# An expert mixer whose gathered rows are dotted, weighted and added in groups of four instead of eight

### What is the reference?

```python
def one_block(args):
    xb, eb, gb = args          # normed tokens, chosen experts, softmax gates
    ue = u[eb]
    ve = v[eb]
    act = jax.nn.gelu(jnp.einsum('bthkd,btd->bthk', ue, xb))
    return jnp.einsum('bthk,bthkd->btd', gb * act, ve)
# h = h + PEER(rms_norm(h));  y = rms_norm(h)
```

### What was edited?

The groups become fifteen of 4 rows, then 2, 1 and 1. The conditions that place the searches of pairs 2 and 3, the gates and their inverses are rewritten so that they stand after the same rows (the search of pair 2 after row 7, and so on); the inverses stand after row 27 and row 35 instead of row 31 and row 39. What a row costs in dots, diagonals and matmuls is the same; seven more gelu and seven more weight instructions are issued, each over 4 columns instead of 8.

```diff
-GROUPS = [(a, a + PART) for a in range(0, ROWS - PART, PART)]
-GROUPS += [(ROWS - 8, ROWS - 4), (ROWS - 4, ROWS - 2), (ROWS - 2, ROWS - 1), (ROWS - 1, ROWS)]
+GROUP = 4
+GROUPS = [(a, a + GROUP) for a in range(0, ROWS - GROUP, GROUP)]
+GROUPS += [(ROWS - 4, ROWS - 2), (ROWS - 2, ROWS - 1), (ROWS - 1, ROWS)]
...
@@ TensorE
             for n in range(len(GROUPS)):
                 add_rows(n)
-                if n < 2:
-                    search(n + 2)
+                if n in (1, 3):
+                    search(n // 2 + 2)
...
@@ ScalarE
             for n in range(len(GROUPS)):
-                if n in (2, 3):
-                    gate_of(n)
+                if n in (4, 6):
+                    gate_of(n // 2)
                 gelu_of(n)
                 diag_of(n)
-                if n < 2:
-                    take_query(n + 2)
+                if n in (1, 3):
+                    take_query(n // 2 + 2)
...
@@ VectorE
             for n in range(len(GROUPS)):
                 dot_rows(n)
-                if n in (3, 4):
-                    invert_gate(n - 1)
+                if n in (6, 8):
+                    invert_gate(n // 2 - 1)
                 weigh(n)
-                if n in (1, 2):
-                    choose(n + 1)
+                if n in (3, 5):
+                    choose(n // 2 + 1)
```

### What did one profiled run look like?

One profiled execution on the slowest core, in us unless ns is written; L12 is line 12 of the kernel. 1 busy time (PEld: TensorE's weight loads), 2 busy tenths in 40 slices (PEclk: granted clock), 3 DMA queues, 4 the chain that ended last, 5 costly groups with the idle time before them and its releaser, 6 DMA issues.

```text
span 295.5 us, 2946 instructions; the slowest of 8 cores (291.1 to 295.5 us)
## 1 busy us (share of the span) xinstructions
PE 177.6 (60%) x992; PEld 87.6 (30%) x992; DVE 151.8 (51%) x456; ACT 65.7 (22%) x174; POOL 60.7 (21%) x68
## 2 busy tenths in 40 slices
PE   7999999999832300296896491290083048019581
PEld 3784445556531200034444230130030012003120
DVE  2646465363550089963598399433434434334452
ACT  2336235412100112200300722200030020021124
POOL 0000000000277000054171055063036016202000
PEclk9999999999995555579596577588579558657788
DMA  6999999999899999879999999999999999999960
GB/s 144 302 298 315 314 368 334 338 337 342 296 332 321 338 337 339 309 179 289 337 334 346 339 335 347 324 347 338 346 325 344 332 339 343 332 342 336 337 221 35
DMA packets 15651, 92.42 MB, mean 313 GB/s; under 512 B 2066, under 2 KB 3474, under 8 KB 6676
## 3 DMA queue, kind: packets, MB, share of 16 engines
q0 software_dynamic: 9216, 67.11, 67.3%
q1 hardware_dynamic: 6420, 25.12, 26.4%
HBM read 91.96 MB, written 0.26 MB: 312 GB/s over the span
## 4 chain that ended last, share of the span: by engine, by line
DMA 35%; PE 30%; another core or an unknown queue 10%; DVE 9%; SPq 6%; ACT 5%; issue 4%; POOL 0%; DVEq 0%; POOLq 0%
DMA ring<-experts,expert 30%; PE Q L340 28%; DVE ring L1077 5%; DMA w_conv<-w_conv 5%; SPq L294 2%; SPq L295 2%; SPq L302 1%; ACT L650 1%; PE Q L586 1%; ACT w_diag L650 1%; PE Q L479 1%; ACT acts L650 1%; ACT q_sb L650 1%; DVE weight L1085 1%
## 5 line engine op out<-in xcount | busy, mean ns | idle before, releaser
L340 PE MATMUL Q<-ring,w_diag 128*64 128x512 f32 x256 | 75.7, 753 | 87.4 <-ACT w_diag L650 87.2
L1077 DVE CUSTOM_DVE_ANT_0 ring<-ring,Q 128x1024 f32<-128x1024 f32 x64 | 76.2, 1219 | 65.3 <-DMA ring<-experts,expert 65.2
L808 POOL DMA_INDIRECT ring<-experts,expert x64 | 60.5, 946 | 208.8 <-PE Q L340 118.5
L340 PEld LDWEIGHTS Q<-ring,w_diag 128*64 128x64 f32 x256 | 23.9, 173 | 137.4 <-issue 137.4
L340 PE MATMUL Q<-wq,hT 128*64 128x128 f32 x256 | 22.0, 312 | 4.0 <-issue 3.9
L650 ACT ACTIVATE acts<-dots,ss 128x8 f32<-128x8 f32 (+3 forms) x11 | 3.3, 298 | 92.7 <-DVEq L1080 92.7
L650 ACT ACTIVATE w_diag<-small_t,weight 128x64 f32<-128x64 f32 x64 | 18.0, 339 | 19.0 <-PE Q L340 15.6
L340 PEld LDWEIGHTS Q<-wq,hT 128*64 128x64 f32 x256 | 16.9, 154 | 8.8 <-issue 8.3
L340 PE MATMUL Q<-w_conv,x 128*32 128x512 f32 (+1 forms) x96 | 17.6, 600 | 0.5 <-DMA w_conv<-w_conv 0.5
L340 PE MATMUL Q<-w_first_t,x 128*128 128x160 f32 (+2 forms) x96 | 14.1, 323 | 0.0
L1006 DVE MAX8 topv<-Q 128x8 f32<-128x128 f32 x8 | 2.3, 293 | 21.2 <-PE Q L340 21.2
(11 more groups left out here) (184 smaller groups left out, 176.0 us busy)
## 6 DMA issues: line engine op xcount, KB each, us to landing
wq<-w_query SPq DMA_DIRECT2D x4, 2048.0 KB, 21.7
w_conv<-w_conv SPq DMA_DIRECT2D x12, 512.0 KB, 15.6
x<-x_cols SPq DMA_DIRECT2D x8, 264.0 KB, 6.8
w_out_conv<-w_out SPq DMA_DIRECT2D x1, 2048.0 KB, 24.6
w_out_att<-w_out SPq DMA_DIRECT2D x1, 2048.0 KB, 29.1
w_first_t<-w_first SPq DMA_DIRECT2D x8, 208.0 KB, 6.8
ring<-experts,expert POOLq DMA_INDIRECT x64, 21.9
w_uq_t<-w_uq SPq DMA_DIRECT2D x1, 768.0 KB, 11.3
```

The lines of the kernel that those rows point to most:

```text
L340: return nc.tensor.matmul(out, lhsT, rhs, start=start, stop=stop)
L808: nc.gpsimd.indirect_dma_start(ring[:, n % SLOTS, :], None, experts_d, bass.IndirectOffsetOnAxis(ap=expert[:, p, j:j + 1], axis=0)).then_i ...
L1077: V.tensor_tensor_reduce(out=ring[:, i % SLOTS, 0:D], in0=ring[:, i % SLOTS, 0:D], in1=Q[0][:, :], scale=1.0, scalar=0.0, op0=ALU.mult, op ...
```

### How fast was the old version?

| what | value |
|---|---|
| time, median of 3 runs | 297.04 us (296.88 to 297.5) |
| the profiled execution's own time | 297.29 us |
| its span, slowest core (core 3) | 295.5 us (all cores: 291.1 to 295.5) |
| PE, PEld busy | 177.6 us (60%), 87.6 us (30%) |
| DVE, ACT, POOL busy | 151.8 us (51%), 65.7 us (22%), 60.7 us (21%) |
| gathers (software queue) | 9216 packets, 67.11 MB in all, 67.3% of 16 engines' span |
| other loads (hardware queue) | 6420 packets, 25.12 MB, 26.4% |
| chain that ended last | DMA 35%, PE 30%, DVE 9%, ACT 5% |

### Faster or slower?

Change in run time: -0.46%.

| | before | after |
|---|---|---|
| time, median of 21 runs each | 297.36 us | 295.95 us |
| ratio, 95% interval | | 0.9954 (0.9941 to 0.9967) |
| the profiled execution's own time | 297.29 us | 295.81 us |
| its span, slowest core | 295.5 us (core 3) | 294.0 us (core 1) |
| its spans, mean of cores 0 to 3 | 294.3 us | 292.8 us |

The kernel is faster by 0.46%, 1.4 us, a third of the 4.2 us that were forecast; the time lies just above the range. Some executions, 3 to 12 us longer than the others of their kernel, have cores of one die or both at a lower granted clock (302.8 us is one of the kernel after), and the ratios and the means of spans leave them out.

A forecast was written before the change was run, and what follows sets the result against it. The DMA engines bound the kernel once the experts are known; the one hole, at the first group, gives at most the smaller of 4.6 and 5.1 us, taken as 4.2 us: 292.8 us, from 291.4 to 295.6.

The forecast's parts named there:

- the filled hole: At the first group DMA falls to 316, 186 and 279 GB/s, 5.1 us of transfer lost; filling it gains 4.2 us.
- The step that failed: At the kernel's end: as the gathers end the kernel, what is filled at the first group comes off, 4.2 us.
- The two bounds of the sum: At the first group: gain at most the smaller of 4.6 us (sooner gelu) and 5.1 us (lost transfer).
- The caution: Last low stretch at the first group, 279 GB/s: part may be the kind of transfer, so 4.2 us was taken.
- That microseconds at the first group reach the end one for one: First group to kernel end: what is filled comes off the end, at most the smaller of 4.6 and 5.1 us.
- That the steady part gives nothing: Late in the gathers: DMA is busy 0.96 to 1.03 of the time, so faster release of slots is worth nothing.
- That the extra instructions are off the path: Seven extra gelu and weight instructions, about 0.5 us each, lie on engines with idle time.
- the way in which it could end slower: Before pair 3's search ends: added gathers slow query-weight loads, slots run dry again, about 299 us; slower 0.05.

The follow-up runs named there:

- the first experiment: Rows 0 to 7 alone split into two groups of four, all later groups unchanged, against the kernel before: ratio 0.996 (0.9936 to 0.9984).

### Why was the prediction right about the place and wrong about the size?

The prediction said that the kernel is bound by DMA from the first gathers on, that smaller groups are worth something only at the first group, where the fourteen slots run dry, and that the filled hole comes off the end: 4.2 us, 292.8 us. Measured: 1.4 us, 295.95 us, ratio 0.9954 (0.9941 to 0.9967).

**Main cause of the gain.** A gather needs a free slot of the ring, and the first slot comes free when the first group has been dotted, weighted and added. With groups of eight the first gather into a freed slot is issued at 124.8 to 126.0 us on cores 0 to 3, when their DMA engines have just run out of gathers (94 to 258 GB/s at 124 to 128 us instead of about 340). With groups of four it is issued at 120.8 to 121.3 us and DMA stays at 336 to 356 GB/s. Splitting the first group alone gave a ratio of 0.996 (0.9936 to 0.9984), splitting all the others and not the first 0.9995 (0.9964 to 1.0027).

**The step that failed, and the main cause of the small size.** The sum took the hole of one core, the slowest of the traced execution, for what the kernel loses, and let 4.2 us of its 5.1 us come off the end. That core had by far the deepest hole. Reckoned in the same way for every core (what was moved from 120 to 140 us, against 338 GB/s), cores 0 to 3 moved 297, 277, 298 and 250 GB/s, so they lost 2.4, 3.6, 2.4 and 5.2 us of transfer, 3.4 us in the mean; cores 4 to 7 moved 340 to 343 GB/s and lost none. By being the slowest, the core of the page had been picked for its hole. Nor did all of the loss come off the end. With the hole filled the last row landed 1.6, 0.7, 2.2 and 3.8 us sooner on cores 0 to 3, 2.1 us in the mean, and their spans shrank by 1.5 us in the mean (294.3 to 292.8). For core 3 alone the forecast was not far off (its span went from 295.5 to 292.5 us), but core 1 had lost 3.6 us of transfer, landed its last row only 0.7 us sooner and is the slowest now (293.7 us before, 294.0 us after). So the mis-sized term is the gain at the end from a filled hole: forecast 4.2 us, measured 1.5 us on the four cores that had the hole (one execution of each kernel), and 1.8 us on a second chip with the first group alone split (20 and 9 executions).

**What the four cores without a hole took away: little.** Cores 4 to 7 had asked for their first freed slot at 112.9 to 115.7 us, 8 to 11 us before about 124 us, when the queues of the others ran empty, and had nothing to gain: their spans averaged 292.4 us before and after. That caps the gain, since the time is that of the slowest of eight. But on the second chip, with the first group alone split, the longest of cores 0 to 3 went from 299.3 to 297.6 us, 1.7 us, and the longest of all eight from 299.5 to 298.1 us, 1.4 us (means of 20 and 9 executions). So the cap cost some 0.3 us there; had all eight cores had such a hole, the gain would still have been about 1.7 us, an estimate from these spans.

**Where the rest of the lost transfer went.** Part of the lead is lost on the last rows. Core 1, before and then after:

```profile
core 1: us, PE busy (x) PEld busy (x) DVE busy (x) ACT busy (x) POOL busy (x), PEclk, DMA share, GB/s
276.00:280.00 4.00, 4.00 (x12) 1.52 (x14) 1.37 (x3) 0.51 (x3) 0.00 (x0) 0.59 0.98 326
280.00:284.00 4.00, 3.03 (x14) 0.75 (x10) 2.49 (x5) 0.88 (x3) 0.00 (x0) 0.98 0.93 356
```

```profile
core 1: us, PE busy (x) PEld busy (x) DVE busy (x) ACT busy (x) POOL busy (x), PEclk, DMA share, GB/s
276.00:280.00 4.00, 4.00 (x12) 1.21 (x10) 1.76 (x3) 0.00 (x0) 0.00 (x0) 0.56 0.93 303
280.00:284.00 4.00, 2.62 (x12) 0.57 (x8) 1.82 (x6) 1.18 (x4) 0.00 (x0) 1.00 0.19 78
```

From 280 to 284 us the DMA engines still had nearly full work before and next to none after, but the last row, whose sixteen parts came in over 5.2 us, landed at 284.7 us after and 285.4 us before. Another 0.5 us of the mean went behind the last landing (8.5 to 9.0 us from there to the end on cores 0 to 3); that stretch was 8.8 us there when the unchanged kernel was traced on another chip, so it can't be put down to the change. Why the last parts spread so stays open.

**The two bounds of the sum.** The 4.6 us by which the slot comes sooner are no gain by themselves, since the new gather is asked for at 121 us, when the queues still hold work until about 124 us (core 3 moved 338 GB/s from 120 to 124 us and 94 from 124 to 128); only what lay behind that was lost before. The caution that the last low stretch (279 GB/s) came from another kind of transfer had no ground either: the query weights were asked for by 57.5 us and took 32.1 us at most, so that they were all there by 90 us, and with the hole filled that stretch ran at 336 GB/s.

**That microseconds at the first group reach the end one for one: right for a hole made deeper, not for one filled.** With four more dots ahead of the first group of eight, 4.6 us of work, the four cores with a hole ended 4.4 us later (298.0 to 302.4 us on average) and the other four where they were (296.4 and 296.3 us); the kernel took 1.014 (1.0102 to 1.0178) of its time. The hole filled gave back 1.5 of the 3.4 us that it had cost in transfer.

**That the steady part gives nothing: right.** With all groups but the first split the ratio was 0.9995. The median from issue to landing of a gather rose from 21.9 to 28.0 us (slowest core of each page) with the earlier release of slots, at the same rate: 339 GB/s before and 338 after, from 140 to 280 us on core 0. More gathers in flight wait longer in a queue that is already full. The Trainium skill, "Perfetto Trace Analysis", section "Engine Utilization", has 358 GB/s as a core's peak of memory bandwidth; the trace's 338 GB/s is 94% of it, which agrees with a stream that has little left to gain.

**That the extra instructions are off the path, and the way in which it could end slower: neither cost anything to be seen.** The fear was that more gathers would slow the loads of the query weights, so that the slots ran dry a second time (299 us, a price worked out from no row). It didn't come; DMA stayed at a share of 0.94 or more on every core from 132 to 144 us. Its premise didn't hold either, since those loads had landed by 90 us.

**Why four cores were late.** In every trace with the gathers unhindered, ScalarE on cores 0 to 3 stood 7 to 13 us and again 4 to 10 us ahead of two small copies in the search for the experts of the second pair of heads, just as the gathers began; there the first dots came at 112 to 116 us, on the other four cores at 96 to 100 us. With the third and later gathers held until that search was over, no core had these waits, and the first freed slot was asked for at 116.3 to 119.1 us on all eight. So the gathers bring them about, whether by being issued or by their traffic. What ScalarE waits for, and why the other four cores are spared, stays open: the trace names no releaser. Whether it is always cores 0 to 3 is open as well: on one chip an untraced execution of the kernel before had cores 4 to 7 the longer by 2.3 us.

### What carries over to other kernels?

Before a hole of the slowest core is put into a sum, read it on every core: the slowest core of one trace is likely to be the one with the deepest hole, and when that is filled another core is the slowest. Here the lost transfer was 5.2 us on that core and 3.4 us in the mean of the four that had a hole, and 1.5 us came off their spans. Cores without the hole cap the gain as well; what the cap takes is read by comparing the longest of the cores that had the hole with the longest of all. Where DMA is full, a slot released earlier is worth what lies behind the moment at which the queues run empty, not the time by which it is earlier. And when one place is the cause, changing that place alone (here the first group) should give the whole gain, which is the cheapest proof of it.

### What did the runs show of the hardware that was not expected?

- The eight cores run one program on equal sizes, yet at one point one die was some 15 us behind the other, most of it hidden behind full DMA engines: the second query copy of pair 1 at 100.6 to 101.9 us on cores 0 to 3 and at 85.3 to 87.3 us on cores 4 to 7. The waits of a core repeat closely from run to run (core 0: 7.14, 7.11, 7.07, 7.10, 7.08 and 7.06 us ahead of the first copy in six traces), and they vanish when the gathers are held.
- Chips differ more than the change is worth: the same kernel before had a median of 297.36 us on the chips of the first comparison and of 301.36 us on the one of the experiments.
- The sixteen parts of one gather land over some 2 to 6 us (a core's median lies between 1.7 and 5.8 us in the traces of before, after and the first experiment), and on the cores where they spread most the last row lands 5.2 us after its first part although the DMA engines as a whole are nearly idle by then (core 1 after: share 0.19 from 280 to 284 us, last landing at 284.7 us). No run tests what sets this spread.
